# First transfers on one queue, gate weights ahead of the second key chunk, the scan ahead of a convolution, q rows turned inside a value product

### What does this kernel compute?

```python
def mlstm_mix(xn, w_in, conv_w, gate_b, norm_g, w_out):      # 4 heads, 128 key and 256 value channels
    proj = xn @ w_in
    qk, v, o, g = jnp.split(proj, [...], axis=-1)             # g: input and forget gate of each head
    qk = silu(causal_dwconv(qk, conv_w))                      # 4 taps
    g = g + gate_b
    i_pre, log_f = g[..., :H], log_sigmoid(g[..., H:])
    # in chunks: b = cumsum(log_f); m_t = running maximum of the exponents;
    # s = (q k^T) * exp(b_t - b_s + i_s - m_t); h = (s v + carried part) / max(|den|, exp(-m_t))
    return (head_rmsnorm(h, norm_g) * sigmoid(o)) @ w_out

def cross_attn(xn, memn, w_q, w_kv, w_o):
    q = xn @ w_q
    k, v = jnp.split(memn @ w_kv, 2, axis=-1)
    p = softmax(einsum('bshd,bmhd->bhsm', q, k) * X_DH ** -0.5)
    return einsum('bhsm,bmhd->bshd', p, v) @ w_o

h = x
h = h + mlstm_mix(rmsnorm(h), ...)
h = h + cross_attn(rmsnorm(h), rmsnorm(mem), ...)
h = h + swiglu(rmsnorm(h), ...)
return rmsnorm(h)
```

### Which lines change?

The four pieces of the first key weight chunk are issued by SyncE instead of ScalarE, each behind the input piece of the same number. The gate weights are issued ahead of the second key weight chunk. On VectorE the convolution of the last head's first half goes from ahead of the scan to behind it. On TensorE the first value product of the memory is cut in two, and the q rows are turned between its halves.

```diff
-            sp.dma_start(head[:, 0:KT + BANK], t["xt_head"]).then_inc(x_piece[0], 16)
-            for k in range(1, 4):
-                sp.dma_start(raw[0][:, k * BANK:(k + 1) * BANK], t["xt_first"][k - 1]).then_inc(x_piece[k], 16)
+            for k in range(4):
+                at_k = slice(k * BANK, (k + 1) * BANK)
+                if k == 0:
+                    sp.dma_start(head[:, 0:KT + BANK], t["xt_head"]).then_inc(x_piece[0], 16)
+                else:
+                    sp.dma_start(raw[0][:, at_k], t["xt_first"][k - 1]).then_inc(x_piece[k], 16)
+                sp.dma_start(wk_raw[:, 0, at_k], t["wk_first"][k]).then_inc(wk_loaded[k], 16)
             load(1)
+            sp.dma_start(gate_w[:, :, :].rearrange("p k g -> p (k g)"), t["gate_w"]).then_inc(gw_loaded, 16)
             sp.dma_start(wk_raw[:, 1, :], t["wk"][0]).then_inc(wk_loaded[4], 16)
-            sp.dma_start(gate_w[:, :, :].rearrange("p k g -> p (k g)"), t["gate_w"]).then_inc(gw_loaded, 16)
             sp.dma_start(XO[:, :, :], t["xo_t"]).then_inc(xo_loaded, 16)
...
-            for k in range(4):
-                sc.dma_start(wk_raw[:, 0, k * BANK:(k + 1) * BANK], t["wk_first"][k]).then_inc(wk_loaded[k], 16)
             for g in range(2):
...
             k_take(1, 0)
-            k_convolve(0, 3)
             k_take(1, 1)
...
             dve.wait_ge(g_turned, 1)
             v.tensor_tensor_scan(amax[:, :], at_ps, ones[0:R, :], 0.0, ALU.max, ALU.mult).then_inc(g_rows, 1)
+            k_convolve(0, 3)
             q_convolve(1)
...
-            def memory_values(i):
+            def memory_values(i, ms=range(MT)):
...
-                for m in range(MT):
+                for m in ms:
                     x = lambda k: [a[:, 4 * g + k, m * P:(m + 1) * P] for a in (MH, ML)]
                     ins = product(PS[:, KV_BANK[4 + b][m], :], [(x(k), (h[:, k, :], lo[:, k, :])) for k in range(4)],
                                   g == 0, g == 1)
-                ins.then_inc(chunk_used, 1)
+                if ms[-1] == MT - 1:
+                    ins.then_inc(chunk_used, 1)
...
-            memory_values(0)
+            memory_values(0, (0,))
             for b in range(2):
                 turn_half(2, b, probs, (xq_copied, b + 1))
+            memory_values(0, (1,))
```

### What does the profiler show before the change?

One profiled execution on the slowest core, in us unless ns is written; L12 is line 12 of the kernel. 1 busy time (PEld: TensorE's weight loads), 2 busy tenths in 40 slices (PEclk: granted clock), 3 DMA queues, 4 the chain that ended last, 5 costly groups with the idle time before them and its releaser, 6 DMA issues.

```text
span 329.9 us, 4310 instructions; the slowest of 8 cores (326.4 to 329.9 us)
## 1 busy us (share of the span) xinstructions
PE 317.9 (96%) x1711; PEld 263.7 (80%) x1711; DVE 242.6 (74%) x282; ACT 199.4 (60%) x247; POOL 17.7 (5%) x29
## 2 busy tenths in 40 slices
PE   6899999899999999999999999999999999999992
PEld 4668888665579979999889888888888888888982
DVE  2449588992884697878597846648988979797974
ACT  3664585129947664753548729377849495958542
POOL 3000101000002401000000000000300000000000
PEclk9999999999999999999999999999999999999998
DMA  6999993016309599999599982479999999999101
GB/s 159 332 325 324 344 326 122 0 39 220 124 13 366 145 294 383 314 321 334 184 306 292 315 307 94 160 221 303 320 346 346 351 342 349 351 342 375 54 0 64
DMA packets 13124, 81.70 MB, mean 248 GB/s; under 512 B 1840, under 2 KB 1840, under 8 KB 3888
## 3 DMA queue, kind: packets, MB, share of 16 engines
q1 hardware_dynamic: 12384, 80.12, 71.9%
q10 hardware_dynamic: 720, 1.31, 1.4%
HBM read 80.90 MB, written 0.52 MB: 247 GB/s over the span
## 4 chain that ended last, share of the span: by engine, by line
PE 60%; issue 27%; DVE 6%; DMA 3%; ACT 1%; POOL 1%; POOLq 0%; SPq 0%; DVEq 0%; ACTq 0%
PE PS L1100 12%; PE PS L1101 12%; PE PS L1102 12%; PE PS L1108 9%; DMA head<-xt_first 3%; DVE kconv L756 2%; PE PS L1298 2%; PE PS L1161 2%; PE PS L1164 2%; PE PS L1167 2%; PE PS L1343 2%; DVE rlo L698 1%; PE PS L1122 1%; PE PS L1429 1%; POOL cols L431 1%
## 5 line engine op out<-in xcount | busy, mean ns | idle before, releaser
L698 DVE TENSOR_TENSOR rlo<-raw,rhi 128x2048 fp32r<-128x2048 f32 (+1 forms) x54 | 119.7, 2238 | 16.6 <-ACT rhi L445 16.1
L445 ACT ACTIVATE rhi<-raw 128x2048 fp32r<-128x2048 f32 (+1 forms) x55 | 102.0, 1871 | 12.2 <-PE PS L1102 12.2
L1100 PE MATMUL PS<-rhi,THL 128*128 128x512 f32 (+1 forms) x144 | 55.3, 384 | 0.0
L1101 PE MATMUL PS<-rlo,THL 128*128 128x512 f32 (+1 forms) x144 | 54.7, 380 | 0.0
L1102 PE MATMUL PS<-rhi,THL 128*128 128x512 f32 (+1 forms) x144 | 54.4, 378 | 0.0
L1102 PEld LDWEIGHTS PS<-rhi,THL 128*128 128x128 f32 x144 | 27.1, 188 | 5.4
L1100 PEld LDWEIGHTS PS<-rhi,THL 128*128 128x128 f32 x144 | 27.1, 188 | 5.0
L1101 PEld LDWEIGHTS PS<-rlo,THL 128*128 128x128 f32 x144 | 27.1, 188 | 4.9
L431 POOL TENSOR_TENSOR cols<-cols 128x2 f32<-128x2 f32 (+2 forms) x8 | 9.4, 1178 | 254.9 <-DVE cols L723 166.8
L756 DVE SCALAR_TENSOR_TENSOR kconv<-kpre,rear,kconv 128x512 f32<-128x512 f32 x24 | 17.8, 750 | 6.1 <-ACT kconv L491 5.5
L1100 PE MATMUL PS<-MH,rhi 128*128 128x256 f32 x64 | 18.2, 285 | 0.0
(11 more groups left out here) (231 smaller groups left out, 627.5 us busy)
## 6 DMA issues: line engine op xcount, KB each, us to landing
raw<-up SPq DMA_DIRECT2D x11, 1024.0 KB, 18.8
raw<-down SPq DMA_DIRECT2D x10, 1024.0 KB, 19.8
raw<-gate SPq DMA_DIRECT2D x9, 1024.0 KB, 18.0
raw<-xn SPq DMA_DIRECT2D x4, 1024.0 KB, 13.3
raw<-mk SPq DMA_DIRECT2D x4, 1024.0 KB, 14.3
raw<-xq SPq DMA_DIRECT2D x4, 1024.0 KB, 7.0
raw<-xo SPq DMA_DIRECT2D x4, 1024.0 KB, 7.3
raw<-xt SPq DMA_DIRECT2D x3, 1024.0 KB, 21.8
```

The source lines that it names most:

```text
L445: sc.activation(rhi[HSLOT[m]][:, 0:split_to(m)], raw[SLOT[m]][:, 0:split_to(m)], ACT.Copy).then_inc(hi_ready, 1)
L698: v.tensor_tensor(rlo[SLOT[m]][:, 0:split_to(m)], raw[SLOT[m]][:, 0:split_to(m)], rhi[HSLOT[m]][:, 0:split_to(m)].bitcast(F32), ALU.subtra ...
L1100: mm(dst, wh, xh, start=first and k == 0, stop=False)
L1101: mm(dst, wh, xl, start=False, stop=False)
```

### How long did it take before?

| | |
|---|---|
| median of three runs | 330.57 us |
| the profiled execution's own time | 331.68 us |
| span of its slowest core (core 1) | 329.9 us |
| spans of the eight cores | 326.4 to 329.9 us |
| TensorE busy | 317.9 us, 96% |
| VectorE busy | 242.6 us, 74% |
| ScalarE busy | 199.4 us, 60% |
| HBM read | 80.90 MB, 247 GB/s over the span |
| all waits of TensorE that the list of waits shows | 1.7, 1.5, 1.4, 1.3 and 0.2 us |

### Faster or slower?

Faster: a run takes 0.89% less time than it did.

The kernel takes 328.31 us after the change (median of four runs, 327.99 to 328.41) against 330.6 us before (330.56 to 330.84). The ratio to runs of before beside it is 0.9911, with an interval of 0.9892 to 0.9931. The medians are 2.3 us apart, the ratio stands for 2.9 us (0.0089 x 330.6). The slowest core of the profiled execution spans 326.5 us, the others 325.0 to 325.9; before it was 326.4 to 329.9, so the change took most from the cores that were late.

A forecast was written before the change was run, and what follows sets the result against it. TensorE, busy 96% of the span, was taken to bound the kernel, so only waits removed from it count: 330.57 - 1.0 (start) - 0.9 (scan) - 0.6 (q rows), about 328.1 us, between 326.4 and 330.4.

The forecast's parts named there:

- The scan: TensorE's 1.31 us wait for the scan vanishes, about 0.4 us returns at the next steps behind the convolution: net 0.9 us.
- The q rows: Half a value product covers the 0.61 us copy that TensorE waited for after turning the q rows: 0.6 us.
- The start: TensorE's 1.52 us wait before its second key piece shrinks as that input/key pair arrives earlier: 1.0 us, at most 1.52.
- The gate weights: Arriving at 21.10 us behind the second key chunk, they would have stopped TensorE; issuing them earlier lets the start's gain through.
- Nothing given back: The rest of the stream follows TensorE, so none of the gain was expected to be lost later.
- The way to a slower time: One queue lands the second pair some 2.5 us later, giving about 331.6 us; chance of slower 0.12.

### Why was the prediction right, and where it was not?

The forecast was 328.1 us, 326.4 to 330.4; the kernel takes 328.31 us instead of 330.6. The causes, with the number that shows each: moving the scan ahead of the convolution gives 0.89 us, and turning the q rows inside the value product gives 0.53 us, on every core, measured between fixed marks on TensorE's timeline. The rest comes from the start, where putting the first pieces on one queue takes away the late cores that set the time: 0.9 to 1.5 us by subtraction from the 2.3 to 2.9 us, or 2.0 us by the times, since with scan and q rows changed and the first transfers as before the kernel took only 0.9 us less (ratio 0.9973, 0.9954 to 0.9991).

- **The scan, forecast 0.9 us: right.** It was said that the wait of 1.31 us would vanish and about 0.4 us return behind the moved convolution. With this edit alone the stretch from the third gate rows to the spread of the maxima took 36.24 us instead of 37.13, with a new wait of 0.45 us.
- **The q rows, forecast 0.6 us: right in kind, a little less in size.** Half a value product (2.74 us) covers the copy of 0.61 us, which left the chain; the stretch with the turn is 0.53 us shorter.
- **The start, forecast 1.0 us with 1.52 us as the upper bound: the size comes near, in part by luck, as the step that led to it failed.** It was said that TensorE loses its time to the second pair of pieces, and that this wait is all there is to win. On the profiled slowest cores the third gate rows came 2.0 us earlier (34.67 to 32.68), more than the bound: the first product began 1.0 us earlier (6.85 to 5.83), and from it to the second key piece it took 0.9 us less. The longest wait of that core, 1.70 us for the first pieces, was in its own list and was passed over. The second pair was not what made cores late: before, cores 1, 3, 4 and 7 began their products late (6.30 to 7.59 us, after waits of 1.1 to 2.4 us), and of these only core 1 shows a wait for the second pair; core 3, without that wait, reached its third gate rows at 34.50, as late as core 1. What was held back was the first pair, and on one core of each pair of cores only. In four profiles with the key pieces on ScalarE's queue the first input piece was split at 3.98 to 4.74 us on one core of each pair and at 5.48 to 8.45 on the other; in three profiles with all on SyncE's queue it was 3.35 to 4.55 us on all 24 cores. With only one key piece issued early on the second queue the late core stayed late (6.33 to 7.03 us), so the other three key pieces are not the cause. With scan and q rows changed in all of them, nine in ten core spans ended by 328.4 us with two queues and by 326.4 us with one. The wait for the second pair went on the slowest core but not everywhere: after the change it is still up to 1.5 us on other cores. The other seven cores of the trace before would have shown that the second pair was not what the late ones had in common.
- **The gate weights, said to be what lets the gain through, since they would have stopped TensorE at 21.10 us: only in part.** With one queue and the gate weights still behind the second key chunk, they were taken up at 18.18 to 19.51 us on four cores at full clock; the 21.10 was core 1's alone, on the other seven cores before it was 17.58 to 18.89. TensorE waited 0.69 to 1.65 us for them, and the typical core took 326.10 us instead of 325.30 (on another chip), but the longest span was only 0.5 us above that of the full change. With the weights early and two queues nothing came of it: the upper tenth of the core spans began at 328.4 us with and without.
- **Nothing given back: right for the time, not for every core.** From the attention to the issue of the last store it takes 112.3 us on every core, before and after. But after the change four cores, none of them the slowest, wait 0.25 to 0.86 us for the third input chunk. And with the start changed alone, the wait for the scan grew from 1.31 us to 1.61 and 1.70 on the two cores that could be measured: on these the gains of the start and of the scan are not simply added up, and why is not known.
- **The way to a slower time, that one queue brings the second pair later, did not come about.** The second input piece was split at 6.25 to 7.18 us over the eight cores, against 6.66 to 11.04 before.

The Trainium skill, page "DMA: Bandwidth & Descriptors", section "Issuing engines are not separate DMA queues", says that transfers started by different engines "will ultimately run on the same 16 DMA engines and interleave with each other". The traces agree: between 1.8 and 4.2 us core 3 before moved 0.25 MB on SyncE's queue and 0.19 MB on ScalarE's, and on the late cores with two queues the first input piece and the first key piece were taken up within 0.3 us of each other (6.04 and 6.28 on core 1 before), with one queue the input piece came 0.3 to 1.4 us ahead. That could account for the input piece but not for the key piece, which also came at 5.25 us at the latest after the change, against up to 7.01 before.

The Trainium skill, page "HBM Reference", section "Specifications (TRN2)", says that the two cores of a domain share its bandwidth. The rates fit sharing, but not equal sharing: with two queues the late core of every pair moved 167 to 218 GB/s between 1.8 and 4.2 us and the early one 209 to 312; with one queue all cores moved 205 to 266. Why the division is uneven with two queues, and what decides which core is late, was not tried and stays open. So does whether the second queue itself does it or what else it changes: with the key pieces off its line SyncE issues its first 1 MB chunk at 2.6 to 3.0 us instead of 4.5. The price of the start by itself stays open as well: without the other two edits it could not be timed, and 22 core spans had a median only 0.15 us below that of before, though the longest was 328.8 us instead of 331.0.

### What carries over to other kernels?

Where all cores run the same program and the slowest counts, read the spans and the first arrivals of all cores before pricing a wait: an edit that helps only the late ones moves the time, and one that helps the early ones does not. Try the first pieces on one queue in the order of their use: here the second queue beside it issued earlier and delivered later on half of the cores. Before two engines answer each other in turn, take out of the path of the answer whatever isn't part of it, and give a copy out of PSUM a product to hide behind; here such waits were the same on every core, and every core lost 0.89 and 0.53 us of them. When an early start is won, look at what it runs into next: a wait further on can grow by part of it.

### What did the runs show that was not expected?

In the profiled execution after the change what makes the slowest core is the rate of its first products. Cores 4 and 7 both have their first key piece at 5.25 us. The timeline of core 4, then of core 7:

```profile
5.83 1.16 PE L1163 MATMUL PS<-rhi,WKH 128*128 128x512 f32 x4 [0.66 <-DVE WKH L765]
...
9.29 1.17 PE L1163 MATMUL PS<-rhi,WKH 128*128 128x512 f32 x4 [0.45 <-ACT WKH L468]
...
5.83 2.05 PE L1163 MATMUL PS<-rhi,WKH 128*128 128x512 f32 x4 [0.66 <-DVE WKH L765]
...
11.03 1.08 PE L1163 MATMUL PS<-rhi,WKH 128*128 128x512 f32 x4
```

Core 7 needs 2.05 us for the four products that take 1.16 us on core 4, and begins its second key piece 1.74 us later. The granted clock of both cores reads 1.00, the full level of 2.4 GHz, from 5.8 to 11 us; on core 7 before it read 0.52, near the level of 1.2 GHz, from 7.5 to 10.5 us. Both cores had come out of the same products on constants and the same wait of 0.66 us, so the rows don't show what halves the rate on one of them. Three of the four late cores before also needed 2.04 to 2.07 us for these four products, after waits of 1.1 to 2.4 us; but core 1 after the change, whose list shows no wait there, needed 2.04 us too, so it is not shown that the wait is the cause.

A transfer of 256 KB on a second queue took some 11 us to arrive, 7.04 to 17.91, when the first queue already held chunks of 1 MB, at a total rate of 321 GB/s between 6 and 26 us on that core. And with late gate weights and one queue, the four cores at full clock wait 0.69 to 1.65 us for a 32 KB transfer that stands behind 1 MB: its place in the line, not its size, sets its price.
